# Decoder block with experts on one core: gather the first slots as rows, and load three expert pieces into other memory

### Which function is being tuned?

```python
def hier_moe(h, w_group, b_group, w_expert, b_expert, w_gate_up, w_up, w_down):
    ...
    g_logits = (hf @ w_group).astype(jnp.float32) + b_group.astype(jnp.float32)
    ...
    comb = (jax.nn.one_hot(g_idx, N_GROUPS, dtype=jnp.float32)[:, :, None]
            * (p_g[:, None] * local)[:, None, :]).astype(h.dtype)
    out = jnp.zeros_like(hf)
    for g in range(N_GROUPS):
        a = jnp.einsum('nd,edf->nef', hf, w_gate_up[g])
        u = jnp.einsum('nd,edf->nef', hf, w_up[g])
        act = jax.nn.silu(a) * u * comb[:, g, :, None]
        out = out + jnp.einsum('nef,efd->nd', act, w_down[g])
    return out.reshape(B, S, D)
...
    mod = (cond @ w_ada[l] + b_ada[l])[:, None, :]
    sh1, sc1, gt1, sh2, sc2, gt2 = jnp.split(mod, 6, axis=-1)
    h = rms_norm(x, ln1_g[l]) * (1.0 + sc1) + sh1
    x = x + gt1 * hybrid_mixer(h, ...)
    h = rms_norm(x, ln2_g[l]) * (1.0 + sc2) + sh2
    x = x + gt2 * hier_moe(h, ...)
```

### Which lines change?

The first quad gathers as rows: four row products, each copied by VectorE to `y_sb` and transposed on TensorE into banks 4 to 7 (and bank 0 for the last two chunks); ScalarE takes 14 of the 16 chunks, VectorE two. Three pieces of the first quad's fourth step (s = 3) are loaded into memory outside the slot rows: two into the lower half of `hT`, where the residual will lie later (after the logits have been read), one into the modulation ring (after its last sum). The two last modulation sums are moved from ahead of the routing into the gather, where VectorE waits. Two copies of the modulation lanes go from VectorE to ScalarE, and three operations that prepare the routing bias and weights move from the first branch unit to the second.

```diff
--- before.py
+++ after.py
@@ -214,6 +214,8 @@
         w0_slot = [ada_a[:, 0:UW0], ada_b[:, 0:UW0], part(at["ada_ring"], UW0)]
         w0_hi, w0_lo = (w[:, 0:3, :].rearrange("p s n -> p (s n)").rearrange("p (s n) -> p s n", s=2)
                         for w in (w_hi, w_lo))
+        EXTRA = 3
+        extra_slot = [part(at["hT"], SLOT), part(at["hT"] + SLOT, SLOT), part(at["ada_ring"], SLOT)]
         bank = [ctx.enter_context(nc.psum_tensor(f"bank{i}", [P, 512], F32)) for i in range(8)]
 
 
@@ -226,6 +228,7 @@
         in_bias = {"a": sem("in_bias_a"), "b": sem("in_bias_b")}
         landed = [sem(f"landed{i}") for i in range(RING)]
         piece_landed = [[sem(f"piece_landed{r}_{e}") for e in range(QE)] for r in range(ROWS)]
+        extra_landed = [sem(f"extra_landed{e}") for e in range(EXTRA)]
         ada_landed = [sem(f"ada_landed{i}") for i in range(ADA_RING)]
 
         consts, rstd_ok, qk_pow, ada_zero, staged = map(sem, ("consts", "rstd_ok", "qk_pow", "ada_zero", "staged"))
@@ -259,9 +262,9 @@
         r_sub, r_exp, onehot_ok, rank_bank, route_ok = map(
             sem, ("r_sub", "r_exp", "onehot_ok", "rank_bank", "route_ok"))
 
-        sel_ok, rank_next, hot_eq, g_hot, g_hot_w, g_bank, g_rows, g_tr, g_raw, g_hotT, g_hotT_out = map(
+        sel_ok, rank_next, hot_eq, g_hot, g_hot_w, g_bank, g_rows, g_tr, g_raw, g_hotT, g_hotT_out, g_half = map(
             sem, ("sel_ok", "rank_next", "hot_eq", "g_hot", "g_hot_w", "g_bank", "g_rows", "g_tr", "g_raw", "g_hotT",
-                  "g_hotT_out"))
+                  "g_hotT_out", "g_half"))
 
         piece_used, e_tanh, e_gate, e_act, e_tr, e_trout = map(
             sem, ("piece_used", "e_tanh", "e_gate", "e_act", "e_tr", "e_trout"))
@@ -485,8 +488,15 @@
             sp.wait_ge(split_used, CREDIT + K_MOE)
             for e in range(QE):
                 load_piece(0, 2, e)
+            for e in range(EXTRA):
+                if e == 0:
+                    sp.wait_ge(logit_bank, 2)
+                elif e == 2:
+                    sp.wait_ge(ada_used, CREDIT + 4 * ADA_SECTION)
+                sp.dma_start(extra_slot[e].rearrange("p (j f) -> p j f", j=4), gate_v[:, e, 3, :, :]
+                             ).then_inc(extra_landed[e], 16)
             for s in range(ROWS, STEPS):
-                for e in range(QE):
+                for e in range(EXTRA if s == ROWS else 0, QE):
                     sp.wait_ge(piece_used, QE * (s - ROWS) + e + 1)
                     load_piece(0, s, e)
             with sp.Fori(1, NQ - 1) as quad:
@@ -920,16 +930,32 @@
             nc.tensor.matmul(bank[5][:, 2 * NE:3 * NE], ones_b[:, :], sel[:, 1, :], start=False, stop=True
                              ).then_inc(rank_bank, 1)
 
-            def gather_columns():
+            def gather_first():
+
+                def rows(q):
+                    for t in range(NT):
+                        mm = nc.tensor.matmul(bank[q][:, :], hot_s[:, t, 0:P], x1[:, t, q * 512:(q + 1) * 512],
+                                              start=(t == 0), stop=(t == NT - 1))
+                    mm.then_inc(g_bank, 1)
+
+                def rows_transposed(q):
+
+                    pe.wait_ge(g_rows, q + 1)
+                    for j in range(4):
+                        out = bank[4 + q] if q < 3 or j < 2 else bank[0]
+                        mm = nc.tensor.transpose(out[:, j * P:(j + 1) * P], chunk_cols(y_sb, q, j), ident[:, :])
+                    mm.then_inc(g_tr, 1)
 
                 pe.wait_ge(g_hot, 2)
-                for q in range(4):
-                    for j in range(4):
-                        for t in range(NT):
-                            mm = nc.tensor.matmul(bank[q][:, j * P:(j + 1) * P], chunk_cols(x1[:, t, :], q, j),
-                                                  hot_s[:, t, 0:P], start=(t == 0), stop=(t == NT - 1))
-                    mm.then_inc(g_tr, 1)
-                pe.sem_inc(g_bank, 4)
+                rows(0)
+                rows(1)
+                rows_transposed(0)
+                rows(2)
+                rows_transposed(1)
+                rows(3)
+                rows_transposed(2)
+                rows_transposed(3)
+                pe.wait_ge(g_half, 1)
 
             def gather_rows(m, n, i):
 
@@ -976,23 +1002,28 @@
 
                 pe.wait_ge(piece_landed[s % ROWS][e], m * (16 * STEPS // ROWS) + 16 * (s // ROWS + 1))
 
-            def columns_in(m, i, s0, b):
+            def columns_in(m, i, s0, b, extra=False):
 
                 for c_ in range(4):
                     s = s0 + c_
                     for j in range(4):
                         for e in range(QE):
-                            if j == 0:
+                            outside = extra and s == ROWS and e < EXTRA
+                            if j == 0 and outside:
+                                pe.wait_ge(extra_landed[e], 16)
+                                pe.sem_inc(piece_landed[0][e], 16)
+                            elif j == 0:
                                 wait_piece(m, s, e)
+                            slot = extra_slot[e] if outside else piece_slot[s % ROWS][:, e, :]
                             o = (i * QE + e) * CAP
                             mm = nc.tensor.matmul(bank[b][e * CAP:(e + 1) * CAP, :], hG[:, 4 * c_ + j, o:o + CAP],
-                                                  piece_slot[s % ROWS][:, e, j * FE:(j + 1) * FE],
+                                                  slot[:, j * FE:(j + 1) * FE],
                                                   start=(c_ == 0 and j == 0), stop=(c_ == 3 and j == 3))
                             if j == 3:
                                 mm.then_inc(piece_used, 1)
 
             def gate(m, i):
-                columns_in(m, i, 0, 4)
+                columns_in(m, i, 0, 4, isinstance(m, int) and m == 0)
 
             def up(m, i):
                 columns_in(m, i, 4, 5)
@@ -1096,7 +1127,7 @@
 
             def moe_pass(ps):
                 if isinstance(ps, int):
-                    gather_columns()
+                    gather_first()
                 else:
                     gather_rows(ps * NQ, ps * NG, 0)
                 pe.wait_ge(g_raw, ps * (4 * NQ) + 4)
@@ -1257,6 +1288,8 @@
 
             def lanes_to_columns(i, col):
 
+                act.wait_ge(ada_red, i)
+                nc.scalar.activation(tmp, bank[7][:, :], ACT.Copy).then_inc(lanes_ok, 1)
                 act.wait_ge(lanes_ok, i)
                 for q in range(4):
                     act.dma_start(cols[:, col, 4 * q:4 * q + 4], tmp[32 * q:32 * q + 1, :].rearrange(
@@ -1397,15 +1430,15 @@
             act.wait_ge(r_sub, 2)
             nc.scalar.activation(rt[:, 11, :, 0:1], rt[:, 10, :, 0:1], ACT.Exp).then_inc(r_exp, 1)
 
-            def take_columns():
-
-                for q in (0, 2):
+            def take_first():
+
+                for q in range(4):
                     act.wait_ge(g_tr, q + 1)
-                    for j in range(4):
+                    for j in range(4 if q < 3 else 2):
                         k = 4 * q + j
-                        ins = nc.scalar.activation(hG[:, k, 0:P], bank[q][:, j * P:(j + 1) * P], ACT.Identity,
+                        ins = nc.scalar.activation(hG[:, k, 0:P], bank[4 + q][:, j * P:(j + 1) * P], ACT.Identity,
                                                    scale=cols[:, C_A2, k:k + 1], bias=cols[:, C_S2, k:k + 1])
-                    ins.then_inc(g_raw, 1)
+                    ins.then_inc(g_raw if q < 3 else g_half, 1)
 
             def take_rows_gathered(m, i):
 
@@ -1442,7 +1475,7 @@
 
             def moe_pass(ps):
                 if isinstance(ps, int):
-                    take_columns()
+                    take_first()
                 else:
                     take_rows_gathered(ps * NQ, 0)
                 gate_tanh_of(ps * NQ)
@@ -1669,8 +1702,6 @@
                     wait()
                     v_.tensor_scalar(qk_rstd[:, :, :], qk_rstd[:, :, :], 1.0 / HD, EPS, ALU.mult, ALU.add
                                      ).then_inc(qk_ms, 1)
-                    ve.wait_ge(ada_red, 1)
-                    v_.tensor_copy(tmp, bank[7][:, :]).then_inc(lanes_ok, 1)
                     for t in range(NT):
                         nk = P * (t + 1)
                         add(v_.tensor_tensor(score[:, t, 0:nk], score[:, t, 0:nk], causal[:, SEQ - nk:SEQ], ALU.min))
@@ -1798,24 +1829,22 @@
                     if nu == 3 and 3 <= i < 7:
                         take_merged(i - 3)
                     sum_half(K_BRANCH + 8 * nu + i)
-                    if nu == 0 and i == 1:
+                    if nu == 1 and i == 1:
                         ve.wait_ge(in_route, 128)
                         add(v_.tensor_tensor(bias_prod, w_route[:, :, :],
                                              cols[:, C_S2, :].unsqueeze(2).broadcast_to([P, KC, NG + NE]), ALU.mult))
                         wait()
-                    if nu == 0 and i == 3:
```

(35 more changed lines are left out.)

### What did one profiled run look like?

The page is one execution under the profiler, slowest core; times in us unless marked ns, Lnnn a source line. Parts: engine busy times, 40 slices in busy tenths (PEclk is TensorE's granted clock), DMA queues, the critical chain, the costliest instruction groups (busy, mean ns, idle before and its releaser), DMA issues.

```text
span 1670.2 us, 18219 instructions
## 1 busy us (share of the span) xinstructions
PE 1365.6 (82%) x7059; PEld 747.4 (45%) x7059; DVE 670.1 (40%) x983; ACT 364.1 (22%) x653; POOL 36.1 (2%) x73
## 2 busy tenths in 40 slices
PE   4999999999999999787777677678677677677766
PEld 1558898888887778642212122122122112122111
DVE  2437899999898899611010010010010010011101
ACT  2224455555563334200101001001001001001000
POOL 1001003000000000000000000000000000000000
PEclk9999999999999999888988988998889898898999
DMA  9997997566679889959999999999999999999998
GB/s 351 398 374 275 363 351 240 194 217 241 212 257 369 308 326 327 387 206 424 424 424 425 425 422 426 420 424 425 424 425 423 426 425 425 425 424 418 425 412 310
DMA packets 134980, 609.41 MB, mean 365 GB/s; under 512 B 18665, under 2 KB 18665, under 8 KB 87277
## 3 DMA queue, kind: packets, MB, share of 16 engines
q1 hardware_dynamic: 126280, 603.66, 91.0%
q10 hardware_dynamic: 8616, 4.58, 0.9%
HBM read 606.08 MB, written 2.10 MB: 364 GB/s over the span
## 4 chain that ended last, share of the span: by engine, by line
PE 43%; DMA 39%; DVE 8%; issue 4%; ACT 3%; SPq 2%; ACTq 0%; POOL 0%; DVEq 0%
DMA arena<-in_w_gate_up 19%; DMA arena<-in_w_up 10%; PE bank L988 8%; DMA arena<-in_w_ada 8%; PE bank L618 5%; PE bank L620 5%; PE bank L619 5%; PE bank L1019 4%; PE bank L941 3%; PE bank L1037 3%; DVE arena L1484 3%; DVE w_lo L1472 2%; DMA arena<-in_w_down 2%; SPq L450 2%; PE bank L670 1%
## 5 line engine op out<-in xcount | busy, mean ns | idle before, releaser
L988 PE MATMUL bank<-arena 128*32 128x512 f32 x2048 | 396.9, 715 | 171.1 <-DMA arena<-in_w_gate_up 93.5
L988 PEld LDWEIGHTS bank<-arena 128*32 128x32 f32 x2048 | 87.1, 127 | 472.2 <-issue 173.0
L618 PE MATMUL bank<-w_hi,hT_hi 128*128 128x512 f32 (+2 forms) x768 | 284.7, 371 | 11.5 <-DVE arena L1830 4.0
L620 PE MATMUL bank<-w_lo,hT_hi 128*128 128x512 f32 (+2 forms) x768 | 275.9, 359 | 0.0
L619 PE MATMUL bank<-w_hi,hT_lo 128*128 128x512 f32 (+2 forms) x768 | 275.6, 359 | 0.0
L1130 ACT ACTIVATE w_hi<-arena 128x1024 fp32r<-128x1024 f32 (+2 forms) x192 | 180.2, 947 | 218.3 <-PE bank L620 214.7
L1472 DVE TENSOR_TENSOR w_lo<-arena,w_hi 128x1024 fp32r<-128x1024 f32 (+2 forms) x192 | 206.4, 1082 | 18.7 <-ACT w_hi L1130 17.9
L1019 PE MATMUL bank<-arena 128*32 128x512 f32 x896 | 149.5, 717 | 43.4 <-DMA arena<-in_w_down 37.5
L1484 DVE SCALAR_TENSOR_TENSOR arena<-arena,cond 128x1024 f32<-128x1024 f32 x128 | 163.7, 1279 | 14.8 <-DMA arena<-in_w_ada 14.7
L618 PEld LDWEIGHTS bank<-w_hi,hT_hi 128*128 128x128 f32 x768 | 144.8, 189 | 36.3 <-DVE w_lo L1472 14.8
L620 PEld LDWEIGHTS bank<-w_lo,hT_hi 128*128 128x128 f32 x768 | 144.6, 188 | 13.0
(11 more groups left out here) (215 smaller groups left out, 980.6 us busy)
## 6 DMA issues: line engine op xcount, KB each, us to landing
arena<-in_w_gate_up SPq DMA_DIRECT2D x128, 1024.0 KB, 19.8
arena<-in_w_up SPq DMA_DIRECT2D x128, 1024.0 KB, 20.9
arena<-in_w_down SPq DMA_DIRECT2D x128, 1024.0 KB, 19.4
arena<-in_w_ada SPq DMA_DIRECT2D x128, 512.0 KB, 6.1
arena<-in_w_in SPq DMA_DIRECT2D x48, 768.0 KB, 4.5
arena<-in_w_ada SPq DMA_DIRECT2D x32, 1024.0 KB, 9.8
arena<-in_w_in SPq DMA_DIRECT2D x24, 752.0 KB, 6.7
arena<-in_w_out SPq DMA_DIRECT2D x16, 1024.0 KB, 7.1
```

Source lines behind the costliest of these rows:

```text
L618: nc.tensor.matmul(out, hi, w_hi[:, s, cols_], start=start, stop=False)
L620: return nc.tensor.matmul(out, hi, w_lo[:, s, cols_], start=False, stop=stop)
L988: mm = nc.tensor.matmul(bank[b][e * CAP:(e + 1) * CAP, :], hG[:, 4 * c_ + j, o:o + CAP], piece_slot[s % ROWS][:, e, j * FE:(j + 1) * FE], ...
```

### How fast was the old version?

| | before |
|---|---|
| median of 3 runs | 1673.66 us (1671.33 to 1674.08) |
| profiled execution | 1671.9 us, span 1670.2 us |
| TensorE busy | 1365.6 us (82%), mean granted clock 0.935 |
| VectorE busy | 670.1 us (40%) |
| ScalarE busy | 364.1 us (22%) |
| bytes read / written | 606.08 MB / 2.10 MB |
| mean rate | 365 GB/s |
| chain of waits, by engine | TensorE 43%, DMA 39%, VectorE 8% |

### What was predicted before the run?

The prediction took the DMA engines to bound the kernel from about 745 us. It summed 7.4 (pieces) + 3 (gather) + 1 (ahead of routing) - 0.3 (gap) = 11 us saved, giving 1662.5 us, range 1658.5 to 1667.

### Faster or slower?

The edit saved 0.67% of the run time.

| | before | after |
|---|---|---|
| median of 6 runs | 1673.12 us (1671.20 to 1675.06) | 1661.80 us (1660.46 to 1664.91) |
| span of the profiled execution | 1670.2 us | 1658.7 us |
| ratio to before | | 0.9933, 95% interval [0.9917, 0.9949] |
| bytes read | 606.08 MB | 606.08 MB |

The change makes the kernel 11.3 us faster (0.67%), with the same bytes. The forecast was 1662.5 us.

What follows compares the result with a forecast made beforehand.

Steps and rivals of the forecast that it cites:

- The loads set the pace from 745 us to the end: From about 745 us DMA engines stay full at 422 GB/s; a microsecond counts if it fills the 708 to 732 us hole.
- Three pieces: Three pieces of gate's step 3 travel inside the hole, at 2.5 us per MB; 7.4 us leave the full stretch.
- a gap of 0.3: Fourth piece of step 3 and first of step 4, released as earlier steps are used, may leave some 0.3 us empty.
- Gather by rows: First quad's gather ahead of gate: 13.6 us by rows against 16.7 us to gate's start by columns, 3 us saved.
- The low clock: TensorE comes out of idleness at the gather; slow first rows add 3 us to the later quad's 11.4 us.
- The share of the last quarter that VectorE takes: In the row gather, sharing the last quarter between ScalarE and VectorE takes off 0.8 us.
- Two modulation sums out of the way of routing: Two sums of 1.3 us each leave VectorE after the out product, one on the chain; about 1 us gained.
- The last logits: Ahead of routing, they limit the gain from moving the two modulation sums to about 1 us.
- Two copies moved to ScalarE and the routing bias prepared one unit later: Work ahead of routing, moved or spread over a later unit: under 1 us, counted as nothing.
- The way to the other side: Row gather broken by waits for VectorE's copies delays gate's first releases 8 to 12 us; 1674 us; no separate chance given.

### Why was the prediction right?

The main cause of the gain: from the first quad on, the kernel is bound by its loads (DMA share 1.01 and 421 to 424 GB/s over 900 us, in both kernels), and ahead of that stretch lay a hole of 22 us in which the DMA engines had no free slot to load into (0.07 busy from 708 to 732 us, 0.62 after the change). The change fills the hole with three pieces of 1 MB and makes it shorter by an earlier gate. Without the early pieces the kernel took 1668.0 us instead of 1661.8; with the pieces added alone to the kernel before, 1666.6 instead of 1673.0. With the pieces in their new memory but loaded only when a slot row would have been free, it took 1667.7: the time of travel is the cause, not the memory. The other part of the gain, 5.0 us with the pieces left out (1668.0 against 1673.0 beside it), comes from the gather by rows and from the two sums moved out of the way of routing.

The Trainium skill, "SBUF — State Buffer", section "A bandwidth-pool intuition that's wrong (but worth ruling out)", gives 436 GB/s for the path between the 16 DMA engines and SBUF (432 measured). The trace agrees: 424 GB/s at a DMA share of 1.01 leaves under 3% to that figure. So next to nothing is left to win by faster loads in this stretch; what is left is to start them earlier.

Step by step:

- *The loads set the pace from 745 us to the end, so every microsecond filled in the hole ahead counts in full.* Right. The span fell by 11.5 us: 1.55 us ahead of the gather, 4.2 us in it, 5.7 us behind gate's start. In three kernels without an early piece gate started at 721.7, 723.1 and 726.3 us, and the last load landed 931.7, 932.0 and 932.1 us after it, so an earlier gate came off the end in full.
- *Three pieces, 7.4 us of transfer less a gap of 0.3.* Right in mechanism, somewhat too large. The traces give 6.6 us as the mean of four kernels with three early pieces against three without, and 5.7 us in the measured pair. The term that was mis-sized is the gap: the queue is not full between the fourth piece and the next step's first, where two slices of 1 us carry 279 and 188 GB/s instead of 425, 0.9 us and not 0.3. The two go out 3.3 us apart, about one gate step (13.94 us for four), and the one piece between them fills 2.5 us. In the first 20 us of gate the kernel after moved 5.89 MB, the kernels with no early piece 6.31 or 6.32, which is 1.0 us. The further difference between 5.7 and 6.6 lies within what the load stretch varies by: its rate differed by 0.2% (1.7 us) between two kernels with the same pieces.
- *Gather by rows, 13.6 us from its first product to gate, 3 us saved.* Right in kind, and the size depends on the execution: 12.48 us and 4.2 saved in the measured pair, 12.5 to 13.9 us (mean 13.0, 3.7 saved) in five kernels that gather by rows. The low clock was sized at 3 us. It cost 1.7 in the kernel after, where the first eight row instructions took 5.34 us against 3.63 us for the same eight in the next quad, and 1.9 to 3.1 in the other four. The share of the last quarter that VectorE takes was near its estimate (11.4 of the later quad + 1.7 - 12.5 = 0.7 us, forecast 0.8). With the gather put back to columns and all else as after, the kernel took 1665.1 us against 1661.8; the intervals of the two overlap.
- *Two modulation sums out of the way of routing, 1 us.* Right in kind, too small: 1.55 us on the trace. In both kernels VectorE's last scaling of an output product starts at 696.9 us; the gather's first product starts at 708.05 instead of 709.60. That stretch was 12.66 us in two traces with the sums ahead of routing and 11.08 to 11.23 us in six with them moved. The move was not run alone. The last logits did limit it, but only the second of the two token tiles waited for them (`bank L881`), for 0.26 us; the first waited for GpSimd:

```profile
700.47 0.26 DVE L1935 SCALAR_TENSOR_TENSOR score<-bank,stat,b_route 128x36 f32<-128x36 f32 x1 [0.81 <-POOL stat L598]
700.98 0.26 DVE L1935 SCALAR_TENSOR_TENSOR score<-bank,stat,b_route 128x36 f32<-128x36 f32 x1 [0.26 <-PE bank L881]
```
- *Two copies moved to ScalarE and the routing bias prepared one unit later, counted as nothing.* No run speaks against it. Undone, the kernel took 1662.2 us against 1661.8, ratios 0.9932 and 0.9933, which would not show a term under 1 us. In the kernel after VectorE has less to do in the first branch unit and then waits 2.72 us for ScalarE there; where TensorE next comes to the modulation reduction in the output product, the traces of before and after stand at 619.70 and 619.75 us.
- *The way to the other side: a row gather broken by waits keeps TensorE at 1.2 GHz into gate, and leaves 1674 us.* It did not happen: from 715 to 735 us the granted clock was 1.00, which is 2.4 GHz, and gate ran its 128 instructions in 13.94 us.

So the total (1662.5 forecast, 1661.8 measured) is better than its parts: in the measured pair the pieces were taken 1.4 us too high, the gather 1.2 us and the routing 0.5 us too low. By the means of the traces it is 0.5 too high, 0.7 and 0.5 too low. That these nearly cancel is luck.

What one piece alone is worth was not settled by time. The kernel with one early piece took 1668.0 us, no less than that with none, where 1666 was expected; the interval of the ratio, [0.9959, 0.9990], holds both. Its trace shows 2.7 us less between gate's start and the last landing, near the 2.5 us of one transfer, but it is the trace of the fastest of twelve executions (1665.5 us), and the cause of the slower ones, up to 1673.0 us, stays open.

### What carries over to other kernels?

In a kernel bound by its loads, look for the stretches in which the DMA engines stand still and ask what the next load waits for: if it is a slot, any memory that is dead at that moment takes a piece, and each piece gives back its own transfer time less the gap that it opens behind itself. Count that gap: the loads behind the early ones still wait for slots to be used, and one piece of 2.5 us does not cover the 3.3 us between two releases. Where a spread of 0.3% between runs hides a term of 2 us, compare traces between two events that bound the term, here gate's start and the last landing, and not spans. Take more than one trace on each side: over 905 us the rate of loading alone differed by 1.7 us between two kernels with the same pieces.

### What did the runs show of the hardware?

The cost of TensorE's low clock at the start of the gather was different in each execution, behind the same routing. In the five kernels that gather the first quad by rows, the first eight row instructions took 5.34, 5.48, 5.77, 6.00 and 6.74 us, where 3.63 us is their time in the next quad at a granted clock of 1.00. In the execution with 6.74 the clock from 708 to 715 us was 0.50, in that with 5.34 it was 0.76:

```profile
708.00:715.00 7.00, 5.98 (x7) 2.53 (x8) 4.62 (x17) 0.00 (x0) 0.00 (x0) 0.50 0.53 224
```

```profile
708.00:715.00 7.00, 6.95 (x16) 3.33 (x17) 5.02 (x16) 1.10 (x4) 0.00 (x0) 0.76 0.78 324
```

(The kernel with one early piece, then the kernel after; PEclk, DMA share and GB/s are the last three columns.)

The clock can fall again inside this chain. In the kernel that has the whole change but gathers by columns it was 0.66 from 725 to 730 us, just as gate began behind a wait of some 1.5 us for the last copies, and gate took 15.64 us instead of 13.94. With the three pieces alone added to the kernel before, gate began behind the same gather and the same wait at 1.00 and took 13.94 us. In that kernel the clock was low (0.55) in the last 26 down products, behind a wait for their load: 6.56 us instead of 3.62.

```profile
725.00:730.00 5.00, 4.39 (x28) 1.23 (x32) 0.56 (x2) 0.00 (x0) 0.00 (x0) 0.66 0.00 0
```

```profile
1649.53 6.56 PE bank L1063 x26
```

The Trainium skill, "TensorE: Matmul & The Clock Gate", section "HAM oscillation — how this bites in real kernels", tells of a kernel whose bursts of matmuls each start at the low clock behind a wait for a load. Ahead of gate the wait was a shorter one, for copies. One trace here agrees with that pattern (0.66 in the rows above) and others do not: the kernel after kept 1.00 through its wait of 1.2 us, and the kernel with the pieces alone through its wait of 1.5 us.

The matmuls of the gather by columns took 15.2 us in all three traces that have it, at granted clocks of 0.51, 0.61 and 0.66 over 708 to 715 us. Its pace is not set by the clock in that stretch: in the kernel before, TensorE ran 23 of its instructions from 710 to 715 us at 0.52, and 24 in the next 5 us at 1.00. Its weight loads lasted 329 ns each, 15.0 of the 15.2 us, against 191 ns for those of the later row gather; whether they are what sets it was not tried.
